# Part of the sample tokens' projection moved from the last-but-one attention tile into the last one

## The chip, the cores and the metric

The kernel runs on one core of a Trainium2 chip. The metric is the device time of one execution in microseconds. In the profile PE is TensorE, DVE VectorE, ACT ScalarE, POOL GpSimd and SP the engine that issues most transfers.

## The reference

One layer of a decoder trunk is computed for a prompt of 1024 tokens and for 64 sample tokens (8 sequences of 8). Only its first part matters here:

```python
xn = rmsnorm(x, norm_attn_g)
h = xn @ w_in
a, b, q, k, v, ga, gb = jnp.split(h, SPLITS, axis=-1)
q = rmsnorm(q.reshape(lead + (N_KV_HEADS, GQA_GROUP, HEAD_DIM)), q_norm_g)
k = rmsnorm(k.reshape(lead + (N_KV_HEADS, HEAD_DIM)), k_norm_g)
s = jnp.einsum('...qkgd,...skd->...qskg', q, k).astype(jnp.float32) * (HEAD_DIM ** -0.5)
# bias and window mask, softmax with a sink per head, then
o = jnp.einsum('...qskg,...skd->...qkgd', p.astype(v.dtype), v)
```

Behind it come a gated causal convolution, the merging of the two branches and a mixture of experts, which the change does not touch.

## The kernel before

The attention phase works on tiles of 128 tokens: tiles 0 to 7 (`NT` = 8) are the prompt, tile 8 is the sample tokens' rows. For each tile q, k and v are 1536 columns of the projection, made in three **pieces** of 512 columns. A piece is 24 products of 128x512 (eight chunks of the inner dimension by three products of 16-bit halves), issued as two **half pieces** of 12, all into the one PSUM bank `psP`. Tile t's attention and the projection of tile t+2 share TensorE: `tile(t)` there places the six half pieces of t+2 between the attention's own steps, so the six of tile 8 stand in tile 6. The last attention tile, tile 7, has nothing left to project; `last_tile` puts runs of products in these places whose output nobody reads (`keep_warm`, L700), 63 in all.

Each engine's order is written out by hand, and engines meet only by semaphores. For one tile:

- TensorE turns q and k (L637, L642), makes four groups of scores (L657), turns the four groups of probabilities (`turn_p`, L679) and multiplies them with the values (`values`, psO, 24 short products each). `turn_o` (L666) turns the output of the tile before.
- VectorE splits turned blocks into a high and a low half (`split_qkv` L468 to L474, `low_p` L463), makes logits (`logits`, L481 to L490), denominators (L498, L501) and the normalised output (`output`, L507). For the tile to come it sums the squares (`mean_squares`, L442, L444) and, once GpSimd has the inverse roots, norms q and k (`norms`, four instructions from L448 to L458).
- ScalarE takes each piece out of PSUM (`piece`, L319), squares it (`squares`, L325, L326), writes high halves (L334, L391) and makes the exponentials (`exps`, L345, L348).
- GpSimd computes the inverse roots of 20 columns (`root`, L262) as soon as `mean_squares` has counted up.
- SP waits until all 27 pieces are multiplied (L231), then loads what the next phase needs first (L233 to L235).

The places in question: `tile` and `last_tile` of TensorE, `tile` of ScalarE, and `tile` of VectorE, in which `mean_squares(t + 1)` stands behind `split_qkv(t)` and `norms(t + 1)` behind `low_p(2)`. In TensorE's and VectorE's code the middle tiles are loops, written once.

Of the kernel before, what the change touches and what calls it, by code (L numbers as in the profile page):

```python
# [28 lines left out]
NT = SEQ // P  # L29
TT = NT + 1  # L30
# [61 lines left out]
def attention_phase(nc, sem, g, A):  # L92

    with ExitStack() as c:
# [70 lines left out]
        proj_done, proj_free = sem("a_proj"), sem("a_proj_free")  # L165
# [130 lines left out]
        def _(act):  # L296
# [44 lines left out]
            def exps(t, grp, lo):  # L341
                n, s = 4 * t + grp, grp % 2
                act.wait_ge(ntop_done, n + 1)
                for r in range(GQ):
                    act.activation(prob[:, s, r, lo:], prob[:, s, r, lo:], ACT.Exp, bias=ntop[:, s, r:r + 1],  # L345
                                   accum_out=den[:, s, r:r + 1]).then_inc(exp_done, 1)
                act.wait_ge(sk_done, n + 1)
                act.activation(esk[:, s], sk[:, s], ACT.Exp).then_inc(esk_done, 1)  # L348
# [36 lines left out]
            def turned_p(t, grp, first):  # L385

                if not first or grp > 1:
                    act.wait_ge(o_done, 4 * t + grp - 1)
                n = GQ if first else KC
                act.wait_ge(T_done, use_p(t, grp) + 1)  # L390
                act.activation(pT_h[:, grp % 2, 0:n], psT[:, 0:n], ACT.Copy, scale=S_X).then_inc(T_high, 1)  # L391

            def tile(t, first=False, last=False):
                lo = P if first else 0
                split_qkv(t)
                if not first:
                    turned(g.oT_h[:, :, ds((t - 1) * P, P)], use_o(t))
                exps(t, 0, lo)
                if not last:
                    piece(t + 2, 0)  # L400
                turned_p(t, 0, first)
                exps(t, 1, lo)
                turned_p(t, 1, first)
                exps(t, 2, lo)
                if not last:
                    piece(t + 2, 1)
                turned_p(t, 2, first)
                exps(t, 3, lo)
                turned_p(t, 3, first)
                if not last:  # L410
                    piece(t + 2, 2)
                    squares(t + 2)

            tile(0, first=True)
            with act.Fori(1, NT - 1) as t:
                tile(t)
            tile(NT - 1, last=True)
            turned(g.oT_h[:, :, (NT - 1) * P:NT * P], use_q(NT))

        @block.vector  # L420
        def _(dve):
# [17 lines left out]
            def mean_squares(t):  # L439

                dve.wait_ge(sq_done, t + 1)
                dve.tensor_reduce(ss[:], sq[:].rearrange("p (h d) -> p h d", d=HD), AX.X, ALU.add).then_inc(ss_done, 1)  # L442
                dve.wait_ge(ss_done, t + 1)
                dve.tensor_scalar(ms[:], ss[:], 1.0 / HD, EPS, ALU.mult, ALU.add).then_inc(ms_done, 1)  # L444

            def norms(t):
                dve.wait_ge(rs_done, t + 1)
                dve.tensor_tensor(qn[:].rearrange("p (h d) -> p h d", d=HD),  # L448
                                  slot(qkv, t)[:, 0:D].rearrange("p (h d) -> p h d", d=HD),
                                  rs[:, 0:NH].unsqueeze(2).to_broadcast([P, NH, HD]), ALU.mult).then_inc(qn_done, 1)  # L450
                dve.tensor_tensor(slot(kn, t).rearrange("p (h d) -> p h d", d=HD),
                                  slot(qkv, t)[:, D:D + KVW].rearrange("p (h d) -> p h d", d=HD),
                                  rs[:, NH:].unsqueeze(2).to_broadcast([P, NKV, HD]), ALU.mult).then_inc(qn_done, 1)
                dve.wait_ge(qn_done, 2 * t + 2)
                dve.tensor_tensor(slot(kn, t).rearrange("p (h d) -> p h d", d=HD), slot(kn, t).rearrange("p (h d) -> p h d", d=HD),
                                  gk[:].unsqueeze(1).to_broadcast([P, NKV, HD]), ALU.mult).then_inc(kn_done, 1)
                dve.wait_ge(kn_done, t + 1)
                dve.tensor_scalar(k2[:], slot(kn, t).rearrange("p (h d) -> p h d", d=HD).unsqueeze(2)  # L458
                                  .to_broadcast([P, NKV, 2, HD]), 1.0, None, ALU.mult).then_inc(k2_done, 1)
# [88 lines left out]
            dve.memset(g.oT_h[:, :, T:TP], 0.0).then_inc(setup_done, 1)  # L548
            dve.memset(g.oT_l[:, :, T:TP], 0.0).then_inc(setup_done, 1)

            def tile(t, first):
                lo = P if first else 0
                n = GQ if first else KC

                def low_p(grp):
                    if not first or grp > 1:
                        dve.wait_ge(o_done, 4 * t + grp - 1)
                    low_turned(pT_l[:, grp % 2, 0:n], pT_h[:, grp % 2, 0:n], use_p(t, grp))

                split_qkv(t)  # L560
                mean_squares(t + 1)
                logits(t, 0, lo)
                if not first:
                    low_turned(g.oT_l[:, :, ds((t - 1) * P, P)], g.oT_h[:, :, ds((t - 1) * P, P)], use_o(t))
                logits(t, 1, lo)
                denominator(t, 0)
                low_p(0)
                logits(t, 2, lo)
                output(t, 0)
                denominator(t, 1)  # L570
                low_p(1)
                logits(t, 3, lo)
                output(t, 1)
                denominator(t, 2)
                low_p(2)
                norms(t + 1)
                output(t, 2)
                denominator(t, 3)
                low_p(3)
                output(t, 3)  # L580
# [1 line left out]
            dve.wait_ge(bias_ld, 16 * (P // COPIES))  # L582
            dve.wait_ge(setup_done, 4)
            tile(0, True)
            with dve.Fori(1, NT) as t:
                tile(t, False)

            low_turned(g.oT_l[:, :, (NT - 1) * P:NT * P], g.oT_h[:, :, (NT - 1) * P:NT * P], use_q(NT))
            dve.wait_ge(kn_done, TT)
# [4 lines left out]
        def _(pe):  # L594
# [26 lines left out]
            def half_piece(t, nb, half):  # L621

                if half == 0:
                    pe.wait_ge(proj_free, 3 * t + nb)
                cols = slice(nb * 512, (nb + 1) * 512)
                for k in range(half * KC // 2, (half + 1) * KC // 2):
                    last = mm3(pe, psP[:], (g.xnT_h[:, k, ds(t * P, P)], g.xnT_l[:, k, ds(t * P, P)]),
                               (w_h[:, k, cols], w_l[:, k, cols]), k == 0, k == KC - 1)
                if half:
                    last.then_inc(proj_done, 1)  # L630
# [68 lines left out]
                for i in range(n):  # L699
                    pe.matmul(psP[:], g.xnT_h[:, i % KC, 0:P], g.xnT_h[:, i % KC, 0:512], start=True, stop=True)  # L700

            def tile(t, odd, first=False):
                turn_qk(t)
                half_piece(t + 2, 0, 0)
                if not first:
                    turn_o(t)
                scores(t, odd, 0, first)
                scores(t, odd, 1, first)
                half_piece(t + 2, 0, 1)
                scores(t, odd, 2, first)  # L710
                turn_p(t, 0, first)
                half_piece(t + 2, 1, 0)
                values(t, 0, first)
                turn_p(t, 1, first)
                scores(t, odd, 3, first)
                half_piece(t + 2, 1, 1)
                turn_p(t, 2, first)
                values(t, 1, first)
                half_piece(t + 2, 2, 0)
                turn_p(t, 3, first)  # L720
                values(t, 2, first)
                half_piece(t + 2, 2, 1)
                values(t, 3, first)

            def last_tile(t, odd):
                pe.wait_ge(proj_free, 3 * TT)
                turn_qk(t)
                keep_warm(10)
                turn_o(t)
                scores(t, odd, 0, False)  # L730
                scores(t, odd, 1, False)
                scores(t, odd, 2, False)
                keep_warm(12)
                turn_p(t, 0, False)
                keep_warm(11)
                values(t, 0, False)
                turn_p(t, 1, False)
                scores(t, odd, 3, False)
                keep_warm(9)
                turn_p(t, 2, False)  # L740
                values(t, 1, False)
                keep_warm(9)
                turn_p(t, 3, False)
                values(t, 2, False)
                keep_warm(9)
                values(t, 3, False)
                keep_warm(3)
# [22 lines left out]
            pe.wait_ge(proj_free, 6)  # L770
            pe.wait_ge(xT_free, TT)
            tile(0, 0, first=True)
            with pe.Fori(0, NT // 2 - 1) as u:
                tile(2 * u + 1, 1)
                tile(2 * u + 2, 0)
            last_tile(NT - 1, 1)

            pe.wait_ge(T_free, use_q(NT))
# [1967 lines left out]
```

## Time and profile before

| | |
|---|---|
| time, median of 3 runs | 1358.18 us (1357.13 to 1359.23) |
| the profiled execution's own time | 1356.3 us |
| its span | 1354.7 us |
| busy TensorE / VectorE / ScalarE / GpSimd | 92% / 79% / 52% / 21% |
| attention tile 7 and what ends the phase | about 265 to 299 us |

The span runs from the first to the last instruction that the profiler saw; 1.6 us of the execution lie around it. The share of busy time is an average over phases. What this change is worth is read from the stretch between 238 and 307 us, which holds the last two attention tiles and the start of the convolution phase.

### The profile page before, as it was taken

The numbers are of one execution on the slowest core, as the hardware profiler recorded it, in microseconds if no ns is written. First come the engines' busy times: TensorE is split into PE (matmuls) and PEld (weight loads), VectorE is DVE, ScalarE is ACT, GpSimd is POOL, SyncE is SP. The second block draws the span as 40 slices with busy tenths as digits, with TensorE's granted clock in tenths as the row PEclk, the third lists the DMA queues.
The fourth block names the chain that finished last, engine by engine and source line by source line (L and its number), as shares of the span: only waits on it lengthen the run. The fifth ranks groups of instructions, "written<-read, shape, count | busy, mean of one in ns | idle before, by whom it ended". The sixth has DMA issues, their size and how long they took to land. (4 is left out here: it accounts for less than half of the span.)

```text
span 1354.7 us, 23771 instructions
## 1 busy us (share of the span) xinstructions
PE 1250.4 (92%) x8852; PEld 737.1 (54%) x8852; DVE 1074.4 (79%) x1303; ACT 703.2 (52%) x1159; POOL 279.6 (21%) x280
## 2 busy tenths in 40 slices
PE   5899999989999999999999999999969999787875
PEld 2456666646666666666655666645535555343432
DVE  5678888875869999999997766537578999777773
ACT  5656666645333542344233744323117988667673
POOL 1282111110000110011000000001342666432223
PEclk9999999999799999999999999999979999999998
DMA  8700000112213442344222155285787899999962
GB/s 330 160 10 1 0 0 0 68 62 64 72 32 120 104 104 81 85 119 118 62 86 65 48 193 194 98 324 171 285 312 263 305 342 365 318 333 326 337 240 41
DMA packets 53072, 211.20 MB, mean 156 GB/s; under 512 B 14561, under 2 KB 15777, under 8 KB 40417
## 3 DMA queue, kind: packets, MB, share of 16 engines
q1 hardware_dynamic: 31888, 156.94, 31.8%
q0 software_dynamic: 18672, 44.42, 13.8%
q10 hardware_dynamic: 2448, 8.98, 1.7%
q8 instruction: 42, 0.69, 0.2%
q14 instruction: 22, 0.17, 0.0%
HBM read 180.97 MB, written 39.72 MB: 163 GB/s over the span
## 5 line engine op out<-in xcount | busy, mean ns | idle before, releaser
L1327 DVE SCALAR_TENSOR_TENSOR big<-c_region,c_taps,big 128x1024 f32<-128x1024 f32 (+1 forms) x120 | 153.1, 1276 | 4.2 <-ACT caT L1024 4.2
L72 PE MATMUL c_psb<-xnT,w_taken 128*128 128x364 f16 x456 | 145.3, 319 | 0.0
L73 PE MATMUL c_psb<-xnT,w_taken 128*128 128x364 f16 x456 | 145.2, 318 | 0.0
L74 PE MATMUL c_psb<-xnT,f_w_l 128*128 128x364 f16 x456 | 145.1, 318 | 0.0
L1327 DVE SCALAR_TENSOR_TENSOR caT<-c_region,c_taps,caT 128x1024 f32<-128x1024 f32 x112 | 142.9, 1276 | 0.0
L72 PE MATMUL o_psH<-e_gu,big 128*128 128x512 f16 x256 | 97.1, 379 | 2.4 <-issue 1.5
L72 PE MATMUL c_psa<-xnT,w_taken 128*128 128x364 f16 x312 | 99.1, 318 | 0.0
L74 PE MATMUL c_psa<-xnT,f_w_l 128*128 128x364 f16 x312 | 99.0, 317 | 0.0
L73 PE MATMUL c_psa<-xnT,w_taken 128*128 128x364 f16 x312 | 99.0, 317 | 0.0
L74 PE MATMUL o_psH<-e_gu,big 128*128 128x512 f16 x256 | 97.0, 379 | 0.0
L73 PE MATMUL o_psH<-e_gu,big 128*128 128x512 f16 x256 | 97.0, 379 | 0.0
L2331 DVE SCALAR_TENSOR_TENSOR e_gu<-e_gu 128x2048 f16<-128x2048 f32 x34 | 77.7, 2289 | 18.2 <-ACT e_gu L2065 18.2
L2003 POOL DMA_INDIRECT y_all<-o_hn,e_idx_y x29 | 69.3, 2391 | 84.0 <-ACT o_hn L2092 68.2
L2065 ACT ACTIVATE e_gu<-e_gu 128x2048 f16<-128x2048 f32 x34 | 64.8, 1910 | 22.7 <-DMA e_gu<-w_gu 22.6
L345 ACT ACTIVATE big<-big,a_ntop 128x256 f32<-128x256 f32 (+1 forms) x128 | 61.5, 483 | 24.9 <-DVE a_ntop L487 24.9
L72 PE MATMUL a_psP<-big,xnT 128*128 128x512 f16 x176 | 66.9, 380 | 0.0
L73 PE MATMUL a_psP<-w_taken,xnT 128*128 128x512 f16 x176 | 66.7, 379 | 0.0
L74 PE MATMUL a_psP<-big,xnT 128*128 128x512 f16 x176 | 66.7, 379 | 0.0
L262 POOL TENSOR_TENSOR a_rs<-a_ms,neg_half 128x20 f32<-128x20 f32 x9 | 31.8, 3537 | 165.7 <-DVE a_ms L444 165.7
L958 POOL DMA_DIRECT2D sc_prompt<-c_region x8 | 4.6, 573 | 287.8 <-DVE c_region L1238 287.8
L1222 DVE SCALAR_TENSOR_TENSOR f_w_l<-w_taken 128x1024 f16<-128x1024 f32 (+1 forms) x48 | 57.7, 1216 | 7.7 <-ACT w_taken L1002 7.6
L1002 ACT ACTIVATE w_taken<-w_taken 128x1024 f16<-128x1024 f32 (+1 forms) x48 | 49.5, 1050 | 24.7 <-PE c_psa L74 13.9
(388 smaller groups left out, 3423.0 us busy)
## 6 DMA issues: line engine op xcount, KB each, us to landing
e_gu<-w_gu SPq DMA_DIRECT2D x34, 1024.0 KB, 23.6
w_taken<-w_feat SPq DMA_DIRECT2D x48, 512.0 KB, 4.0
e_d<-w_dn SPq DMA_DIRECT2D x17, 1024.0 KB, 22.4
xnT<-w_gu SPq DMA_DIRECT2D x14, 1024.0 KB, 30.4
big<-w_gu SPq DMA_DIRECT2D x14, 1024.0 KB, 32.9
c_region<-gates POOLq DMA_DIRECT2D x8, 1092.0 KB, 5.9
xnT<-w_dn SPq DMA_DIRECT2D x7, 1024.0 KB, 29.3
big<-w_dn SPq DMA_DIRECT2D x7, 1024.0 KB, 30.0
```

Of the source, the lines that this page charges most:

```text
L72: pe.matmul(out, stat[0], mov[0], start=start, stop=False)
L73: pe.matmul(out, stat[0], mov[1], start=False, stop=False)
L74: return pe.matmul(out, stat[1], mov[0], start=False, stop=stop)
L262: pool.tensor_tensor(rs[:], ms[:], g.neg_half[:, 0:NH + NKV], ALU.pow).then_inc(rs_done, 1)
L345: act.activation(prob[:, s, r, lo:], prob[:, s, r, lo:], ACT.Exp, bias=ntop[:, s, r:r + 1], accum_out=den[:, s, r:r + 1]).then_inc(exp_don ...
L958: pool.dma_start(A["sc_prompt"][ds(k * P, P), :], glu[:, p, SEQ:SEQ + HIST].rearrange("p a n -> p (a n)")).then_inc(hist_ps, 16)
L1002: act.activation(w_h[:, pos], slot32(n).rearrange("p (k m) -> p k m", k=KC), ACT.Copy, scale=S_W).then_inc(w_high, 1)
L1222: dve.scalar_tensor_tensor(w_l[:, pos], slot32(n).rearrange("p (k m) -> p k m", k=KC), S_W, w_h[:, pos], op0=ALU.mult, op1=ALU.subtract).t ...
L1327: dve.scalar_tensor_tensor(y_j, glu[:, p, j:j + SEQ], tap, y_j, op0=ALU.mult, op1=ALU.add).then_inc(tap_done, 1)
L2003: pool.indirect_dma_start(out=A["y_all"], out_offset=bass.IndirectOffsetOnAxis(ap=idx_y[:, p:p + 1], axis=0), in_=y_o[:, p], in_offset=Non ...
L2065: act.activation(gu_h[:, p, halves[half]], gu32[f][:, halves[half]], ACT.Copy, scale=S_W).then_inc(gu_high[half], 1)
L2331: dve.scalar_tensor_tensor(gu_l[:, p, halves[half]], gu32[load[0]][:, halves[half]], S_W, gu_h[:, p, halves[half]], op0=ALU.mult, op1=ALU. ...
```

## The change

Of the six half pieces of tile 8, tile 6 keeps four. The last piece (k and v columns) moves into tile 7, where its two halves take the places of two runs of `keep_warm`. In tile 6 runs of 5 and 7 unread products stand where the two halves stood; a later run in tile 7 shrinks from 9 to 7. ScalarE takes the last piece out and squares it in tile 7, between the second group's exponentials and that group's high half. VectorE's `mean_squares(8)` moves in tile 7 from behind `split_qkv` to just ahead of `norms(8)`. Loops are one step shorter, with the odd tiles written out.

```diff
@@ ScalarE
-            def tile(t, first=False, last=False):
+            def tile(t, first=False, pieces=3):
...
                 exps(t, 1, lo)
+                if pieces == 1:
+                    piece(t + 1, 2)
+                    squares(t + 1)
                 turned_p(t, 1, first)
...
-                if not last:
+                if pieces > 2:
                     piece(t + 2, 2)
                     squares(t + 2)
...
-            with act.Fori(1, NT - 1) as t:
+            with act.Fori(1, NT - 2) as t:
                 tile(t)
-            tile(NT - 1, last=True)
+            tile(NT - 2, pieces=2)
+            tile(NT - 1, pieces=1)
@@ VectorE
                 split_qkv(t)
-                mean_squares(t + 1)
+                if not last:
+                    mean_squares(t + 1)
...
                 low_p(2)
+                if last:
+                    mean_squares(t + 1)
                 norms(t + 1)
@@ TensorE, tile
-                half_piece(t + 2, 2, 0)
+                if pieces == 3:
+                    half_piece(t + 2, 2, 0)
+                else:
+                    pe.wait_ge(proj_free, 3 * TT - 1)
+                    keep_warm(5)
                 turn_p(t, 3, first)
                 values(t, 2, first)
-                half_piece(t + 2, 2, 1)
+                if pieces == 3:
+                    half_piece(t + 2, 2, 1)
+                else:
+                    keep_warm(7)
                 values(t, 3, first)
@@ TensorE, last_tile
-                pe.wait_ge(proj_free, 3 * TT)
                 turn_qk(t)
...
                 scores(t, odd, 1, False)
+                half_piece(t + 1, 2, 0)
                 scores(t, odd, 2, False)
-                keep_warm(12)
                 turn_p(t, 0, False)
-                keep_warm(11)
+                half_piece(t + 1, 2, 1)
                 values(t, 0, False)
                 turn_p(t, 1, False)
                 scores(t, odd, 3, False)
-                keep_warm(9)
+                pe.wait_ge(proj_free, 3 * TT)
+                keep_warm(7)
                 turn_p(t, 2, False)
```

VectorE near the end of tile 7, before (these rows are the body of the loop, of which tile 7 is the last pass; lines here are those of the kernel before):

```order
L463 SCALAR_TENSOR_TENSOR a_pT_l<-a_psT,a_pT_h 128x1024 [waits a_T_high]
L448 ISA [waits a_rs]
L448 TENSOR_TENSOR c_gate<-qkv,a_rs 128x1024
L451 ISA
L451 TENSOR_TENSOR a_kn<-qkv,a_rs 128x256
L454 ISA
L455 TENSOR_TENSOR a_kn<-a_kn,a_gk 128x256 [waits a_qn]
L458 TENSOR_SCALAR a_k<-a_kn 128x512 [waits a_kn]
```

The same place after (tile 7 is written out; the lines of the changed kernel are four higher here):

```order
L467 SCALAR_TENSOR_TENSOR a_pT_l<-a_psT,a_pT_h 128x1024 [waits a_T_high,a_o]
L446 TENSOR_REDUCE a_ss<-a_sq 128x20 [waits a_sq]
L448 TENSOR_SCALAR a_ms<-a_ss 128x20 [waits a_ss]
L452 TENSOR_TENSOR c_gate<-qkv,a_rs 128x1024 [waits a_rs]
L455 TENSOR_TENSOR a_kn<-qkv,a_rs 128x256
L459 TENSOR_TENSOR a_kn<-a_kn,a_gk 128x256 [waits a_qn]
L462 TENSOR_SCALAR a_k<-a_kn 128x512 [waits a_kn]
```

The reduction and the mean moved in between `low_p(2)` and the instruction that waits for the roots `a_rs`; in tile 7 they no longer stand ahead of the first logits.

ScalarE in tile 7 behind the second group's exponentials, before:

```order
L345 ACTIVATE big,a_den<-big,a_ntop 128x256 [waits a_ntop]
L345 ACTIVATE big,a_den<-big,a_ntop 128x256 x3
L348 ACTIVATE a_esk<-a_sk 128x4 [waits a_sk]
L391 ACTIVATE a_pT_h<-a_psT 128x1024 [waits a_T,a_o]
L345 ACTIVATE big,a_den<-big,a_ntop 128x256 [waits a_ntop]
```

And after:

```order
L348 ACTIVATE a_esk<-a_sk 128x4 [waits a_sk]
L319 ACTIVATE qkv<-a_psP 128x512 [waits a_proj]
L325 ACTIVATE a_sq<-qkv 128x1024 [waits a_proj_free,a_ss]
L326 ACTIVATE a_sq<-qkv 128x256
L391 ACTIVATE a_pT_h<-a_psT 128x1024 [waits a_T,a_o]
L345 ACTIVATE big,a_den<-big,a_ntop 128x256 [waits a_ntop]
```

Three instructions came in ahead of the high half of group 1 (L391); they left the end of tile 6.

## Rows read from the trace of the kernel before

**Rows 1.** VectorE in a stretch: its length, busy time, TensorE clock, DMA share, GB/s.

```profile
268.00:292.90 24.90, 24.14 (x41) 1.00 0.29 108
```

**Rows 2.** VectorE in time, end of tile 6, start of 7: start us, length us, idle before.

```profile
264.82 0.42 DVE L507 SCALAR_TENSOR_TENSOR a_o<-a_psO,a_rden 128x256 f32<-128x256 f32 x1 [1.25 <-PE a_psO L74]
...
269.45 1.48 DVE L442 TENSOR_REDUCE a_ss<-a_sq 128x20 f32<-128x1280 f32 x1
270.97 0.17 DVE L444 TENSOR_SCALAR a_ms<-a_ss 128x20 f32<-128x20 f32 x1
271.08 1.23 DVE L481 SCALAR_TENSOR_TENSOR big<-a_psS,a_bias 128x1024 f32<-128x1024 f32 x1
```

**Rows 3.** VectorE in time, the second half of tile 7.

```profile
282.97 1.23 DVE L463 SCALAR_TENSOR_TENSOR a_pT_l<-a_psT,a_pT_h 128x1024 f16<-128x1024 f32 x1
...
287.52 1.23 DVE L463 SCALAR_TENSOR_TENSOR a_pT_l<-a_psT,a_pT_h 128x1024 f16<-128x1024 f32 x1
288.66 1.22 DVE L448 TENSOR_TENSOR c_gate<-qkv,a_rs 128x1024 f32<-128x1024 f32 x1
...
291.66 1.22 DVE L463 SCALAR_TENSOR_TENSOR a_pT_l<-a_psT,a_pT_h 128x1024 f16<-128x1024 f32 x1
...
296.65 1.23 DVE L463 SCALAR_TENSOR_TENSOR oT_l<-a_psT,oT_h 128x1024 f16<-128x1024 f32 x1 [2.30 <-ACT oT_h L330]
```

**Rows 4.** GpSimd in time: a root of one column, and tile 8's of 20.

```profile
58.12 0.54 POOL L247 TENSOR_TENSOR n_rstd<-n_ms,neg_half 128x1 f32<-128x1 f32 x1
...
271.22 3.53 POOL L262 TENSOR_TENSOR a_rs<-a_ms,neg_half 128x20 f32<-128x20 f32 x1 [25.77 <-DVE a_ms L444]
```

**Rows 5.** VectorE in time, where it waits for GpSimd before the tiles begin.

```profile
58.70 1.28 DVE L426 SCALAR_TENSOR_TENSOR oT_l<-oT_h,n_rstd,oT_l 128x1024 f32<-128x1024 f32 x1 [2.98 <-POOL n_rstd L247]
```

**Rows 6.** ScalarE in time: the last piece's exit, q's high half, tile 7's high half.

```profile
264.15 0.60 ACT L319 ACTIVATE qkv<-a_psP 128x512 f32 x1 [2.36 <-PE a_psP L74]
...
266.20 1.09 ACT L334 ACTIVATE a_qT_h<-a_psT,gq 128x1024 f16<-128x1024 f32 x1
...
281.58 1.02 ACT L391 ACTIVATE a_pT_h<-a_psT 128x1024 f16<-128x1024 f32 x1 [1.34 <-PE a_psT L679]
```

**Rows 7.** One group of scores (L657) alone on TensorE: length, PE and weight loads busy.

```profile
244.60:245.50 0.90, 0.84 (x24) 0.67 (x24) 1.00 0.00 0
```

**Rows 8.** TensorE in time, in tile 7.

```profile
268.67 1.09 PE L666 MATMUL a_psT<-ident,a_o 128*128 128x128 f32 x8 [0.18 <-DVE a_qT_l L468]
...
274.66 1.24 PE L700 MATMUL a_psP<-xnT 128*128 128x512 f16 x5
...
284.71 1.06 PE L679 MATMUL a_psT<-ident,big 128*128 128x128 f32 x8 [0.40 <-ACT big L345]
...
292.95 0.20 PE L72 MATMUL a_psO<-a_v_h,a_pT_h 128*128 128x64 f16 x1 [0.21 <-DVE a_pT_l L463]
...
294.50 1.06 PE L781 MATMUL a_psT<-ident,a_o 128*128 128x128 f32 x8
```

**Rows 9.** All engines in stretches: length, PE, PEld, DVE, ACT, POOL busy, clock, DMA, GB/s.

```profile
295.60:299.20 3.60, 0.00 (x0) 0.00 (x0) 1.63 (x3) 1.02 (x1) 0.00 (x0) 1.00 0.00 0
299.50:306.10 6.60, 6.60 (x31) 3.68 (x32) 3.44 (x9) 4.18 (x6) 0.97 (x1) 0.50 0.37 79
...
708.90:711.30 2.40, 0.00 (x0) 0.00 (x0) 2.40 (x3) 1.01 (x1) 0.00 (x0) 1.00 0.00 0
712.40:715.60 3.20, 3.20 (x5) 1.16 (x4) 2.31 (x2) 0.00 (x0) 0.00 (x0) 0.50 0.60 164
```

**Rows 10.** TensorE in time at the lower clock: unread products, and eight turned blocks.

```profile
301.73 3.60 PE L1586 MATMUL c_psb<-xnT 128*128 128x512 f16 x8
...
992.73 1.97 PE L2461 MATMUL o_psT<-ident,o_hn 128*128 128x128 f32 x8 [2.12 <-DVE o_hn L2176]
```

**Rows 11.** SP's load of the next phase's first weights; all engines in a stretch behind it.

```profile
264.05 1.31 SPq L233 DMA_DIRECT2D w_taken<-w_feat  x3
...
276.00:280.00 4.00, 3.73 (x29) 2.18 (x30) 3.84 (x8) 2.83 (x9) 0.00 (x0) 1.00 0.01 2
```

More of the change, by code:

```diff
@@ L398, in tile @@
                 exps(t, 0, lo)
-                if not last:
+                if pieces > 1:
                     piece(t + 2, 0)
@@ L402, in tile @@
                 exps(t, 1, lo)
+                if pieces == 1:
+                    piece(t + 1, 2)
+                    squares(t + 1)
                 turned_p(t, 1, first)
                 exps(t, 2, lo)
-                if not last:
+                if pieces > 1:
                     piece(t + 2, 1)
@@ L409, in tile @@
                 turned_p(t, 3, first)
-                if not last:
+                if pieces > 2:
                     piece(t + 2, 2)
@@ L549, in _, with tile @@
             dve.memset(g.oT_l[:, :, T:TP], 0.0).then_inc(setup_done, 1)
-            def tile(t, first):
+            def tile(t, first, last=False):
                 lo = P if first else 0
@@ L584, in _ @@
             tile(0, True)
-            with dve.Fori(1, NT) as t:
+            with dve.Fori(1, NT - 1) as t:
                 tile(t, False)
+            tile(NT - 1, False, True)
             low_turned(g.oT_l[:, :, (NT - 1) * P:NT * P], g.oT_h[:, :, (NT - 1) * P:NT * P], use_q(NT))
@@ L700, in keep_warm, with tile @@
                     pe.matmul(psP[:], g.xnT_h[:, i % KC, 0:P], g.xnT_h[:, i % KC, 0:512], start=True, stop=True)
-            def tile(t, odd, first=False):
+            def tile(t, odd, first=False, pieces=3):
                 turn_qk(t)
@@ L772, in _ @@
             tile(0, 0, first=True)
-            with pe.Fori(0, NT // 2 - 1) as u:
+            with pe.Fori(0, NT // 2 - 2) as u:
                 tile(2 * u + 1, 1)
                 tile(2 * u + 2, 0)
+            tile(NT - 3, 1)
+            tile(NT - 2, 0, pieces=2)
             last_tile(NT - 1, 1)
```

## The prediction, made blind

> **What bounds the kernel now.** The page comes first, for the shares by phase; the change lies in the last two attention tiles, so from there on the views are the timelines of single engines between 238 and 307 us and the busy time in stretches. The first question is which engine sets the length of an attention tile. VectorE does: in tile 7 it is busy 24.14 of 24.90 us [rows 1], and the gaps are those between dependent instructions. Outside that stretch it stops only at the end of a tile: in tile 6 it stood idle for 1.25 us, from 263.57 to 264.82, until TensorE had multiplied the last values [rows 2]. TensorE is nearly as busy by the profile, but in tile 7 63 of its products are unread fillers, and its own waits name VectorE and ScalarE: 0.18 us for q's low half at 268.67, 0.40 us for exponentials at 284.71, 0.21 us for the last low half at 292.95 [rows 8]. So a microsecond added to VectorE's row of work in tile 7 is one added to the phase; one taken from TensorE is not one gained.
>
> Behind the phase stands a barrier: TensorE has nothing from 295.60 to 299.20, and its clock then reads 0.50, the lower of its two levels (1.2 of 2.4 GHz), from 299.50 to 306.10 [rows 9]. No later phase starts at a fixed time, so what the attention phase loses or gains goes to the end in full.
>
> **The end of tile 6.** TensorE loses the two half pieces (24 products) and gets 12 unread ones. Five products take 1.24 us with a tail of 0.38 [rows 8], so 0.215 us each, 2.6 us a half piece. Only the run right ahead of `values(3)` counted, since its end was late for VectorE. The gain lies between nothing and the whole idle time of 1.25 us [rows 2]; most of that is the values themselves, and in tile 7 they start 0.07 us behind the low half (292.88 by [rows 3], 292.95 by [rows 8]). I take **-0.2**. ScalarE no longer takes out and squares the last piece here, which held it from 264.15 until q's high half at 266.20 [rows 6]; that high half can now follow the turning of q, some 0.3 us sooner: **-0.3**. So q's low half, k's and v's, and with them `turn_o`, come 0.5 us earlier: 268.2 for 268.67 [rows 8].
>
> **The head of tile 7.** `mean_squares(8)` leaves VectorE's row ahead of the first logits, which frees 271.08 - 269.45 = 1.63 us [rows 2]. Not all of it is gained, since the logits wait for the scores: `turn_o` at 268.2 with its 1.0, then a group of scores, 0.84 us [rows 7], end at 270.05. The logits start near 270.1 instead of 271.08 [rows 2]: **-1.0 in all** by now (both bounds: -0.5, if the scores are late, and -2.1, if they were never waited for). The half piece between the second and third group of scores takes 2.6 us in which TensorE had fillers.
>
> **The middle of tile 7.** ScalarE gets the last piece and the squares between the exponentials of group 1 and that group's high half. They take 2.05 us (264.15 to 266.20) [rows 6], and start when those exponentials end, at 279.2 on the new clock of events (2.4 us before the high half of 281.58, shifted by 1.0). They end at 281.25; the high half wanted 280.6. It ends at 282.3, and the low half starts there instead of 282.97 - 1.0 = 281.97 [rows 3]: **+0.3**. So -0.65 is left, and `low_p(2)` starts at 286.9 instead of 287.52. Queued behind ScalarE's new block are the exponentials of groups 2 and 3; TensorE's `turn_p(2)` followed the high half by 284.71 - 281.58 = 3.13 us [rows 6, 8], now at 284.4, just in time for VectorE.
>
> **The end of tile 7, the dear part.** VectorE now runs `mean_squares(8)` right behind `low_p(2)` and must then wait for GpSimd's roots, because `norms(8)` is the next instruction. Before, the roots were made from 271.22 to 274.75 [rows 4] and needed at 288.66 [rows 3], hidden 14 us deep under logits and low halves. Nothing covers them now. The reduction and mean cost 1.63 us [rows 2] and a latency of 0.1; the root of 20 columns takes 3.53 us [rows 4]; VectorE goes on 0.04 us behind such a root (58.12 + 0.54 against 58.70) and was held 2.98 us once by GpSimd already [rows 5, 4]. Together **+5.35**: the wait is 3.7 of it. VectorE's queue is in order, and behind the wait stand the norms, `output(2)`, the third denominator, `low_p(3)` and `output(3)`; TensorE's `values(3)` waits for the last low half, and the phase ends with it. From 288.66 on everything comes at -0.65 + 5.35 = **+4.7**.
>
> Of the root's price the Trainium skill would make something else: GPSIMD Engine Reference, section 3.1, gives some 2.6 cycles per element at 1.2 GHz for a two-input elementwise addition, which for 20 columns would be an estimated 0.04 us beside a fixed part, so that the wait would shrink to that fixed part. The trace contradicts it for this power: 3.53 us for 20 columns and 0.54 us for one [rows 4], 0.16 us per further column. The row decides.
>
> **TensorE's clock.** While VectorE waits, TensorE has nothing between its last full run, ended near 292.5, and `values(3)` at 297.6: about 5 us. An idle stretch of 2.40 us (708.90 to 711.30) was already followed by the lower clock [rows 9]. So the last values, three fillers and eight turned blocks should run at it or partly so. From the values' first to the turning took 294.50 - 292.95 = 1.55 us and the turning 1.06 [rows 8]; at the lower clock eight such blocks took 1.97, and eight fillers 3.60, 0.43 each [rows 10]. That is +0.9 for the turning, +0.65 for three fillers and up to +0.5 for the values: 2.05 in full, 0.9 if the clock falls late, nothing if it holds. I take **+1.7**. The next phase began at the lower clock before too, so that costs nothing new; where the clock rises again may move by a microsecond or so either way.
>
> The Trainium skill (TensorE: Matmul & The Clock Gate, Part 4) says that transposes don't count as activity for the clock. The trace is in line with it, since the clock stayed at 0.50 through the transposes that open the phase at 299.50 [rows 9]. By that rule tile 7's stretch of turned blocks and a wait around 283 to 286 us might cost the clock too; that is in the fourth case below.
>
> **The load.** SP's wait for piece 27 ends with `half_piece(8, 2, 1)` at 278.6 instead of 264.05. The load was done by 276 to 280 (DMA share 0.01) [rows 11]; moved by 14.6 us it ends at 290 to 295, ahead of the next phase at about 306. It is hidden; if it weren't, each microsecond beyond the barrier would count in full.
>
> **The sum.** -0.2 - 0.3 - 0.5 + 0.35 + 5.35 + 1.7 = **+6.4 us**. Against the profiled execution's 1356.3 us (span 1354.7 and 1.6 around it) that is 1362.7. The median shown stands 1.9 above that execution, so I forecast **1364.6 us**.
>
> **The rivals.**
> *The roots are hidden* (chance 0.07). The wait would have to be near nothing, because a root is cheap or VectorE has slack. Then -0.65 + 1.7 for the reduction is left, +1.0, or -0.65 if the reduction is hidden as well: 1357.5 to 1359.2. Against it: the root of tile 8 itself took 3.53 us [rows 4], started right behind its mean [rows 2], and VectorE is full. The rate of the Trainium skill's page above would make this case.
> *TensorE sets both tiles* (0.03, faster). Then the 12 products fewer in tile 6 are a gain of 12 x 0.215 = 2.6 us, one more in tile 7 brings 0.2, and VectorE's stall falls into slack: 1355.4. It decides if VectorE's slack before the last low half exceeds 4.7 us. For it speaks only TensorE's high share; against it the 24.14 of 24.90 us [rows 1].
> *More is lost on the clock* (0.10). It falls in tile 7 before `turn_p(2)`: that turning (+0.9) and 24 values (+0.5) reach VectorE late since it has no slack there, and the recovery in the next phase comes later by up to 2 us of half speed, +1.0. Together with the sum above +8.8: about 1367 to 1369.
> *My case* holds 0.80, its own range 1362 to 1367.
>
> **How the numbers follow.** A measurement tells about 0.2% (2.7 us) from no change. Slower than that: my case and the dearer one, less a little for a clock that holds and a fuller gain at the head: 0.89. Within: the hidden roots and that remainder, 0.08. Faster: 0.03. The low end goes by +4.7 without the clock and the head's gain at 2.1 instead of 1.0: +3.6 and thus 1361.8; the high end is the dearer case at 1368.
>
> **What would show it.** Right: VectorE idle for 3.7 us ahead of the first norm (L452) in tile 7, released by GpSimd's `a_rs`; the first logits of tile 7 about 1.0 us earlier than before; the last low half 4.7 later; a clock of 0.50 before the barrier; TensorE's first transpose of the next phase near 305.9. Wrong: a root of tile 8 done before VectorE needs it, a first norm within a microsecond of 288, or TensorE as the releaser of that place.

## The result, and the profile after

The changed kernel took 1363.42 us (median of 7 runs, 1361.67 to 1364.24), the kernel before beside it 1357.21 (7 runs, 1356.25 to 1359.23): a ratio of 1.0041, with a 95% interval of 1.0029 to 1.0052. It is slower, by some 5.6 us of 1357 (0.0041 times that; the ratio goes by all runs, and the two medians are 6.2 us apart). The forecast was 1364.6 us, with a range of 1361.8 to 1368.

The profiled execution's span is 1360.0 us. The page's shares hardly differ from before:

```profile
PE 1250.9 (92%) x8839; PEld 737.5 (54%) x8839; DVE 1074.9 (79%) x1303; ACT 703.1 (52%) x1159; POOL 276.0 (20%) x280
```

TensorE has 13 products fewer (8839 for 8852) and VectorE as many as before: the loss can't be read here. It can be read in VectorE's timeline of tile 7. The columns are start, length, and in brackets the idle time before and what ended it; these rows answer to [rows 2, 3].

```profile
265.78 0.42 DVE L511 SCALAR_TENSOR_TENSOR a_o<-a_psO,a_rden 128x256 f32<-128x256 f32 x1 [1.04 <-PE a_psO L74]
...
271.01 1.23 DVE L485 SCALAR_TENSOR_TENSOR big<-a_psS,a_bias 128x1024 f32<-128x1024 f32 x1 [1.03 <-PE a_psS L665]
...
283.13 1.22 DVE L467 SCALAR_TENSOR_TENSOR a_pT_l<-a_psT,a_pT_h 128x1024 f16<-128x1024 f32 x1
...
287.68 1.21 DVE L467 SCALAR_TENSOR_TENSOR a_pT_l<-a_psT,a_pT_h 128x1024 f16<-128x1024 f32 x1
288.80 1.48 DVE L446 TENSOR_REDUCE a_ss<-a_sq 128x20 f32<-128x1280 f32 x1
290.31 0.18 DVE L448 TENSOR_SCALAR a_ms<-a_ss 128x20 f32<-128x20 f32 x1
294.13 1.23 DVE L452 TENSOR_TENSOR c_gate<-qkv,a_rs 128x1024 f32<-128x1024 f32 x1 [3.64 <-POOL a_rs L262]
...
297.14 1.21 DVE L467 SCALAR_TENSOR_TENSOR a_pT_l<-a_psT,a_pT_h 128x1024 f16<-128x1024 f32 x1
299.98 0.42 DVE L511 SCALAR_TENSOR_TENSOR a_o<-a_psO,a_rden 128x256 f32<-128x256 f32 x1 [1.62 <-PE a_psO L74]
303.19 1.23 DVE L467 SCALAR_TENSOR_TENSOR oT_l<-a_psT,oT_h 128x1024 f16<-128x1024 f32 x1 [2.78 <-ACT oT_h L330]
```

GpSimd's root of tile 8 (timeline of GpSimd) fills the wait exactly:

```profile
290.57 3.53 POOL L262 TENSOR_TENSOR a_rs<-a_ms,neg_half 128x20 f32<-128x20 f32 x1 [43.97 <-DVE a_ms L448]
```

The reader is to see three things: the wait of 3.64 us ahead of the first norm with GpSimd as its releaser, which stands in no row of before; the reduction at 288.80 right ahead of it; and the longer gaps at 299.98 (1.62 us for 1.04 before) and 303.19 (2.78 for 2.30).

An absolute start can't be compared between the two traces, because the changed kernel's start-up happened to run about a microsecond late before anything changed. So the comparison counts from VectorE's first low half of tile 6. In the timelines of before and after that is:

```profile
238.02 1.28 DVE L468 SCALAR_TENSOR_TENSOR a_qT_l<-a_psT,gq,a_qT_h 128x1024 f16<-128x1024 f32 x1 [2.08 <-ACT a_qT_h L334]
```

```profile
239.17 1.28 DVE L472 SCALAR_TENSOR_TENSOR a_qT_l<-a_psT,gq,a_qT_h 128x1024 f16<-128x1024 f32 x1 [2.07 <-ACT a_qT_h L334]
```

Each entry below is a start in the timeline less 238.02 or 239.17 (or the same row of another kernel):

| start of, us from the first low half of tile 6 | before | after | difference |
|---|---|---|---|
| q's low half, tile 7 | 29.30 | 28.59 | -0.71 |
| first logits, tile 7 | 33.06 | 31.84 | -1.22 |
| low half of group 2 | 49.50 | 48.51 | -0.99 |
| first norm of tile 8 | 50.64 | 54.96 | +4.32 |
| last low half | 53.64 | 57.97 | +4.33 |
| last output | 55.91 | 60.81 | +4.90 |
| low half of the last turned output | 58.63 | 64.02 | +5.39 |
| next phase, TensorE | 61.47 | 66.84 | +5.37 |
| first product of the next phase | 68.52 | 73.22 | +4.70 |
| end of the span | 1116.68 | 1120.83 | +4.15 |

TensorE's side of the end of tile 7 (timeline), beside [rows 8]:

```profile
298.41 0.23 PE L72 MATMUL a_psO<-a_v_h,a_pT_h 128*128 128x64 f16 x1 [5.28 <-DVE a_pT_l L467]
...
299.68 1.47 PE L708 MATMUL a_psP<-xnT 128*128 128x512 f16 x3
300.94 1.15 PE L798 MATMUL a_psT<-ident,a_o 128*128 128x128 f32 x8
...
306.01 1.88 PE L1539 MATMUL c_psm<-ident,c_gate 64*64 64x64 f32 x16 [3.92 <-PEq L2634]
```

TensorE stood idle for 5.28 us, where it was 0.21 before. The view by stretches (length; PE, PEld, DVE, ACT, POOL busy; clock; DMA share; GB/s) has its clock:

```profile
293.20:298.30 5.10, 0.00 (x0) 0.00 (x0) 4.06 (x8) 0.00 (x0) 0.90 (x1) 0.95 0.02 3
298.40:300.30 1.90, 1.89 (x26) 1.56 (x27) 0.32 (x1) 0.00 (x0) 0.00 (x0) 0.50 0.00 0
```

The last values run at 0.50, the lower of the two levels (1.2 GHz); from the values to the turning it is 298.41 to 300.94, 2.53 us for 1.55 before. The turning itself took 1.15 us, nearly its 1.06 of before, so in this execution the clock came back about when it began.

SP's load and its queue (timeline of SP) moved as far as the last piece did, and in the stretch above at 293.20 the DMA share is down to 0.02:

```profile
279.63 1.31 SPq L233 DMA_DIRECT2D w_taken<-w_feat  x3
```

### The profile page after: what moved, and what is told of

It reads as the page before. It is cut to its first block and busy times, and to the rows that moved or that the text cites. A ratio compares the mean times of both kernels' runs of the same rounds, so it can differ in the third digit from the quotient of the medians.

```text
span 1360.0 us, 23642 instructions
## 1 busy us (share of the span) xinstructions
PE 1250.9 (92%) x8839; PEld 737.5 (54%) x8839; DVE 1074.9 (79%) x1303; ACT 703.1 (52%) x1159; POOL 276.0 (20%) x280
## 5 line engine op out<-in xcount | busy, mean ns | idle before, releaser
L74 PE MATMUL c_psb<-xnT,f_w_l 128*128 128x364 f16 x456 | 145.7, 320 | 0.0
L72 PE MATMUL o_psH<-e_gu,big 128*128 128x512 f16 x256 | 98.6, 385 | 2.4 <-issue 1.5
L74 PE MATMUL c_psa<-xnT,f_w_l 128*128 128x364 f16 x312 | 99.0, 317 | 0.0
L73 PE MATMUL o_psH<-e_gu,big 128*128 128x512 f16 x256 | 98.3, 384 | 0.0
L74 PE MATMUL o_psH<-e_gu,big 128*128 128x512 f16 x256 | 98.0, 383 | 0.0
L74 PE MATMUL a_psP<-big,xnT 128*128 128x512 f16 x176 | 66.7, 379 | 0.0
```

The source lines that it names most:

```text
L72: pe.matmul(out, stat[0], mov[0], start=start, stop=False)
L73: pe.matmul(out, stat[0], mov[1], start=False, stop=False)
L74: return pe.matmul(out, stat[1], mov[0], start=False, stop=stop)
```

## The experiments

Theory: the root of tile 8, made when VectorE already needs it, costs some 4.3 us net of what the head of the tile gains, and TensorE's lower clock behind the wait about one more. Rivals: the moved piece itself (TensorE's and ScalarE's new order), and the longer code. Each diff is against the kernel that the text names.

**The reduction earlier.** Against the changed kernel, VectorE's tile:

```diff
                 low_p(1)
+                if last:
+                    mean_squares(t + 1)
                 logits(t, 3, lo)
...
                 low_p(2)
-                if last:
-                    mean_squares(t + 1)
                 norms(t + 1)
```

> The changed kernel with one move on VectorE: mean_squares(8) stands behind low_p(1) of tile 7, ahead of the fourth group's logits, instead of behind low_p(2). ScalarE's squares are done by then (282.03 us in the changed kernel's trace). Theory 'the uncovered root': the root of 3.53 us is made under logits(3) and low_p(2), VectorE's wait of 3.64 us ahead of the first norm goes, TensorE's idle time before the last values falls from 5.28 to about 1.7 us, so its clock holds until the barrier; 3.6 plus about 1 us less than the changed kernel, 0.7 us above the kernel before (the reduction's 1.63 still stands in VectorE's row). Rival 'the moved piece itself' (TensorE's order and ScalarE's three instructions in tile 7 cost the time): no change against the changed kernel, about +6 us against before. Rival 'the longer code' (loops written out): the same +6.

Measured: 1359.98 us (11 runs), 1.0018 times before (1.0008 to 1.0028). VectorE's timeline shows the first norm right behind the low half, with no wait:

```profile
288.78 1.21 DVE L467 SCALAR_TENSOR_TENSOR a_pT_l<-a_psT,a_pT_h 128x1024 f16<-128x1024 f32 x1
289.91 1.21 DVE L452 TENSOR_TENSOR c_gate<-qkv,a_rs 128x1024 f32<-128x1024 f32 x1
```

The next phase starts at 62.04 on the scale of the table, 4.80 sooner than in the changed kernel and 0.57 later than before (0.7 expected). One move on VectorE took back nine tenths of the loss in the phase (4.80 of 5.37), with the piece and the code as they were. The timed difference against before (+0.18%, some 2.4 us, 1.1 to 3.8 by the interval) is larger than the trace's 0.57. The end of the span in this profile is only 0.64 above before's, but the profiled execution (1357.64 us) was among the fastest of this kernel; where the other 1.8 us come from stays open.

**The reduction late, nothing else.** Against the kernel before, VectorE's tile, its last pass written out:

```diff
                 split_qkv(t)
-                mean_squares(t + 1)
+                if not last:
+                    mean_squares(t + 1)
...
                 low_p(2)
+                if last:
+                    mean_squares(t + 1)
                 norms(t + 1)
```

> The kernel before, with all six half pieces of tile 8 in tile 6, with one part of the change alone: in tile 7 mean_squares(8) stands behind low_p(2), right ahead of norms(8). Theory 'the uncovered root': the reduction's 1.63 us leave the head (0.5 us gained there, where the scores are then waited for), and stand with the root's 3.6 us at the end: about +4.8 us until the last low half, and about 1 us more by the lower clock, so +5 to +6 us against the kernel before, as much as the whole change. Rivals 'the moved piece' and 'the longer code' (VectorE's tile 7 is written out here too, TensorE's not): the piece stays where it was, so within 1 us of the kernel before.

Measured: 1365.81 us (5 runs), 1.0060 times before (1.0046 to 1.0074). VectorE:

```profile
295.18 1.23 DVE L448 TENSOR_TENSOR c_gate<-qkv,a_rs 128x1024 f32<-128x1024 f32 x1 [3.64 <-POOL a_rs L262]
```

The same wait of 3.64 us stands in a kernel whose projection is untouched; the last low half is at 58.44 (+4.80, as expected), the next phase at 68.08 (+6.61). Of the 6.61, 1.81 (6.61 - 4.80) are the clock, which here was at 0.50 through the turning too. The timed cost, some 8.1 us (6.2 to 10.0), is above the 5 to 6 expected, and what the trace's 6.61 leaves of it stays open. The part alone costs at least what the whole change costs. Both rivals fall with this run and the one above: neither the piece nor TensorE's longer code is needed for the loss.

**The norms last.** Against the changed kernel:

```diff
                 if last:
                     mean_squares(t + 1)
-                norms(t + 1)
+                else:
+                    norms(t + 1)
                 output(t, 2)
                 denominator(t, 3)
                 low_p(3)
                 output(t, 3)
+                if last:
+                    norms(t + 1)
```

> The changed kernel with norms(8) moved on VectorE from ahead of output(2) to behind output(3) of tile 7; mean_squares(8) stays behind low_p(2). Theory 'the uncovered root': the root then lies under the third output, the fourth denominator, the last low half and the last values; the four norms lie under the turning of the last output, where VectorE sat idle for 2.3 us before. 6 to 7 us less than the changed kernel and 0.5 to 1.2 us less than the kernel before. Rival 'the moved piece' or 'the longer code': at most 2.4 us (the norms' own time) less than the changed kernel, so still 3.5 us or more above before.

Measured: 1356.32 us (11 runs), 0.9985 times before (0.9975 to 0.9995). VectorE:

```profile
288.00 1.48 DVE L446 TENSOR_REDUCE a_ss<-a_sq 128x20 f32<-128x1280 f32 x1
289.51 0.18 DVE L448 TENSOR_SCALAR a_ms<-a_ss 128x20 f32<-128x20 f32 x1
290.49 0.42 DVE L511 SCALAR_TENSOR_TENSOR a_o<-a_psO,a_rden 128x256 f32<-128x256 f32 x1 [0.80 <-PE a_psO L74]
...
293.36 0.42 DVE L511 SCALAR_TENSOR_TENSOR a_o<-a_psO,a_rden 128x256 f32<-128x256 f32 x1 [1.04 <-PE a_psO L74]
293.70 1.21 DVE L452 TENSOR_TENSOR c_gate<-qkv,a_rs 128x1024 f32<-128x1024 f32 x1
...
296.09 1.22 DVE L467 SCALAR_TENSOR_TENSOR oT_l<-a_psT,oT_h 128x1024 f16<-128x1024 f32 x1
```

The root is covered, the reduction stands where VectorE still waits 0.80 us behind it, and the norms fill the gap ahead of the low half of the last turned output, which was 2.30 us before [rows 3]. The next phase starts at 60.70, 6.14 sooner than in the changed kernel and 0.77 sooner than before: once the wait is gone, the change and the norms' move together are a small gain. The first product of the next phase gains more, 66.13 for 68.52, since the clock stayed up into the phase's first transposes in this execution.

**TensorE kept busy through the wait.** Against the changed kernel, `last_tile`:

```diff
                 values(t, 2, False)
-                keep_warm(9)
+                keep_warm(32)
                 values(t, 3, False)
```

> The changed kernel with 32 instead of 9 unread products between the third and the fourth group's values of tile 7 (6.9 us at the higher clock), so that TensorE is not idle while VectorE waits for the root. VectorE's row is untouched. Theory 'the lower clock is the second term': the clock holds, the last values, three fillers and eight turned blocks run at 2.4 GHz, and the phase ends about 1 us sooner than in the changed kernel; VectorE's wait stays at 3.6 us and with it some 4.3 us of the loss. Rival 'all of it is the wait': no change against the changed kernel. If the clock term was as large as predicted, 1.7 us less.

Measured: 1361.83 us (7 runs), 1.0031 times before (1.0020 to 1.0043). VectorE's wait is still 3.64 us and the last low half still at 57.97, but TensorE's clock stays up (view by stretches):

```profile
293.20:298.30 5.10, 5.10 (x25) 2.17 (x23) 3.71 (x8) 0.00 (x0) 1.26 (x1) 1.00 0.00 0
298.40:302.00 3.60, 2.65 (x36) 1.77 (x35) 0.73 (x2) 0.58 (x1) 0.00 (x0) 1.00 0.00 0
```

The next phase starts at 65.78, 1.06 sooner than in the changed kernel, and 4.31 behind before. So in these profiles the second term is 1.06 us, and the wait's is the rest. The timed gain (1.0031 beside 1.0041) agrees in sign and size, but the two intervals overlap, so the timing alone doesn't show it.

**TensorE's load in tile 6 restored.** Against the changed kernel, `keep_warm(5)` and `keep_warm(7)` in `tile`:

```diff
-                    keep_warm(5)
+                    keep_warm(12)
...
-                    keep_warm(7)
+                    keep_warm(12)
```

> The changed kernel with 12 and 12 unread products in tile 6 in place of 5 and 7, so that TensorE has as much to do there as before the change. Tests the small term at the end of tile 6. Theory: the last values of tile 6 start 0.2 us later against VectorE's low half, and nothing else changes: within 0.3 us of the changed kernel. Rival 'TensorE sets tile 6': 12 products, 2.6 us, slower.

Measured: 1363.16 us (6 runs), 1.0039 times before (1.0026 to 1.0052), so it can't be told from the changed kernel. In TensorE's timeline the last values of tile 6 now follow the fillers directly and late:

```profile
262.11 2.75 PE L708 MATMUL a_psP<-xnT 128*128 128x512 f16 x12
264.70 0.19 PE L72 MATMUL a_psO<-a_v_h,a_pT_h 128*128 128x64 f16 x1
```

VectorE's low half ended at 264.36 there, so they start 0.34 late for 0.06 in the changed kernel (264.74 and 264.80): q's low half of tile 7 is at 28.88 for 28.59. The term is 0.29 us, not 2.6. The rest of this profile's difference (next phase at 67.91 for 66.84) is the clock: it was at 0.50 through the turning too.

**Both moves.** Against the changed kernel, the reduction behind `low_p(1)` and the norms behind `output(3)`:

```diff
                 low_p(1)
+                if last:
+                    mean_squares(t + 1)
                 logits(t, 3, lo)
...
                 low_p(2)
-                if last:
-                    mean_squares(t + 1)
-                norms(t + 1)
+                if not last:
+                    norms(t + 1)
...
                 output(t, 3)
+                if last:
+                    norms(t + 1)
```

> The changed kernel with both moves: mean_squares(8) behind low_p(1) and norms(8) behind output(3) of tile 7. If the root alone counts, this equals the kernel with the norms moved alone. My reading of the order says more: ahead of the fourth group's logits the reduction delays that group's exponentials and high half by 1.6 us, while behind low_p(2) VectorE would have waited for them anyway. So about 1.5 us more than with the norms moved alone, 0.5 to 1 us above the kernel before.

Measured: 1359.49 us (12 runs), 1.0015 times before (1.0006 to 1.0024). It is slower than the norms' move alone, as expected, and by more: the next phase starts at 63.32, 2.62 behind. VectorE's idle time ahead of `output(2)` is 2.72 us (`[2.72 <-PE a_psO L74]`) for 0.80. Of the 2.62, 1.6 is the delay of group 3 by the reduction; the other 1.0 is the clock, which fell behind a stretch in which TensorE waited 1.94 us for group 3's exponentials:

```profile
289.47:291.40 1.93, 0.00 (x1) 0.02 (x1) 1.60 (x4) 1.90 (x9) 0.73 (x1) 1.00 0.62 259
292.50:295.50 3.00, 3.00 (x29) 1.78 (x26) 1.63 (x4) 1.02 (x1) 0.00 (x0) 0.50 0.03 5
```

The nine fillers there took 3.22 us for 2.11 in the kernel with the norms' move, which is about that 1.0.

**The norms last, in the kernel before.** The same move of `norms` without the change's other parts; VectorE's last pass is written out, as in the changed kernel:

```diff
                 low_p(2)
-                norms(t + 1)
+                if not last:
+                    norms(t + 1)
...
                 output(t, 3)
+                if last:
+                    norms(t + 1)
```

> The kernel before with norms(8) moved behind output(3) of tile 7, projection untouched. Tells how much of a gain of the norms' move belongs to that move alone. The last low half can't start before ScalarE's high half of the fourth group ends (291.21 us in the trace of before), so it comes 0.4 us sooner than 291.66: 0.4 us less than before. If the norms' 2.4 us were gained in full, 2.4 less.

Measured: 1356.63 us (11 runs), 0.9995 times before (0.9986 to 1.0004): no difference that can be told. In the trace the last low half is at 53.34 (-0.30) and the next phase at 61.15 (-0.32). VectorE now waits where it worked (timeline):

```profile
293.75 0.42 DVE L507 SCALAR_TENSOR_TENSOR a_o<-a_psO,a_rden 128x256 f32<-128x256 f32 x1 [2.18 <-PE a_psO L74]
```

So the norms' move alone is worth little; it is worth 6.14 us where a root would be waited for. The run also shows that VectorE's written-out pass costs nothing that can be told. Against it, the kernel with the norms last under the change starts the next phase 0.45 us sooner (60.70 for 61.15); the timed intervals of the two overlap, so the gain by the rest of the change rests on the traces.

**A version that beats both.** The kernel with the norms last, and TensorE kept busy behind the last turning, up to the barrier:

```diff
             last.then_inc(T_done, 1)
+            keep_warm(14)
```

> The kernel with norms(8) behind output(3) of tile 7 (projection split as in the change), and 14 more unread products on TensorE behind the turning of the last output, 3.0 us that end about when VectorE's last copies do. TensorE's idle time ahead of the barrier falls from 3.9 to about 1 us. Theory: the clock holds into the next phase, whose first transposes and 12 fillers took 7.05 us to the first product at the lower clock in the trace of before; they take 4.7 us, bound by VectorE's first low half. 2 us less than the kernel with the norms' move alone, 3 to 4 us less than before. Rival: the transposes and small products at the phase's start let the clock fall anyway a little later; then at most 1 us less.

Measured: 1355.46 us (8 runs), 0.9979 times before (0.9968 to 0.9989), the lowest ratio of all, and clear of before, but its interval overlaps with that of the norms' move alone (0.9985): the 2 us expected between these two are not shown. TensorE (timeline):

```profile
295.39 3.19 PE L711 MATMUL a_psP<-xnT 128*128 128x512 f16 x14
299.75 1.05 PE L1543 MATMUL c_psm<-ident,c_gate 64*64 64x64 f32 x16 [1.18 <-PEq L2638]
300.64 0.38 PE L1546 MATMUL c_psa<-ident,w_taken 64*64 64x64 f32 x4
300.95 2.76 PE L1607 MATMUL c_psb<-xnT 128*128 128x512 f16 x12
304.40 0.33 PE L72 MATMUL c_psb<-xnT,w_taken 128*128 128x364 f16 x1 [0.68 <-DVE f_w_l L1243]
```

TensorE's idle time ahead of the barrier is 1.18 us for 3.92, its first 16 transposes take 1.05 for 1.88, and the first product comes 4.65 us behind the phase's start for 7.05 before, now waiting for VectorE's low half of the weights. It stands at 65.49, 3.03 sooner than before, though only 0.64 sooner than in the profile of the norms' move alone, where the clock had in part held by itself.

**The same fillers in the kernel before.** The same line added to the kernel before:

> The kernel before with the same 14 unread products behind the last turning alone. Tells what of the former run belongs to the clock at the barrier. Theory: 2.3 us less than before. Rival as there: at most 1 us less.

Measured: 1356.92 us (11 runs), 0.9987 times before (0.9978 to 0.9996), a small gain (some 1.8 us, 0.5 to 3.0 by the interval); the first product is at 66.40, 2.12 sooner (2.3 expected). The phase itself starts at 61.75, 0.28 later than before, because the fillers end a little behind VectorE.

**The changed kernel again.** No edit.

> The changed kernel itself, once more beside the others. Its profiled execution was the fastest of its runs. Expected 5 to 6.5 us above before on the same chip; in the trace VectorE waits 3.64 us for the root again, the next phase starts 5.4 us later after tile 6's first low half than in before, within 1 us for where the clock falls.

Measured: 1363.15 us (5 runs), 1.0041 times before (1.0027 to 1.0054), the first ratio again. The wait reads 3.65 us and the last low half is at 57.98. From there on the two profiles of one and the same kernel part: the next phase starts at 67.62, 0.78 later than in the first, since here the clock was low through the turning too. So the clock term is 1.04 us in the one (5.37 - 4.33) and 1.81 in the other (67.62 - 61.47 - 4.34).

## Why the prediction was right

By its own steps, with what they measured:

- *The end of tile 6*, -0.2 and -0.3: together -0.71. TensorE's part was 0.29 by the run with the load restored, the remaining 0.42 is put down to ScalarE's high half, which no longer waits behind the last piece's squares (with the load restored it started 0.45 us sooner than before).
- *The head of tile 7*, -1.0 in all: -1.22. The logits wait 1.03 us for the scores, as described; had the reduction's 1.63 been gained in full, it would have been -2.3.
- *The middle*, +0.35: the low half of group 2 stands at -0.99, so +0.23 (the sum took 0.35 where its own times give 0.33).
- *The root*, +5.35: from -0.99 to +4.32 it is +5.31. The wait is 3.64 for 3.7, its releaser `a_rs`. That it is the cause is shown by two runs that move the reduction or the norms alone, and by the one that puts the reduction late in the kernel before.
- *The clock*, +1.7 out of 0 to 2.05: 1.04 and 1.81 in two profiles of the changed kernel, nothing where TensorE was kept busy. The mechanism is shown; its size depends on when the clock falls and rises against the end of the phase, which differs between executions. The row that the prediction went by, the lower clock behind 2.40 us of idle time [rows 9], is no rule: see the last section.
- *The load*: hidden.
- *The next phase* was forecast to cost nothing new. The first product gave 0.67 back (+5.37 to +4.70) in the one profile, and 1.14 (+6.15 to +5.01) in the other.

The sum for the phase was +6.4; the profiles have +5.37 and +6.15 at the barrier, the timed ratio is worth 5.6. So the mechanism was right and the sum 0.3 to 1.0 us high. The forecast time is 1.2 us above the measured median; it started from 1358.18 for the kernel before, whose median beside the changed kernel came out at 1357.21. That the first transpose stands at 306.01 for the 305.9 forecast is luck: this trace runs 1.15 us late at tile 6, and on before's scale the row is at 304.86.

That the ends of the spans are only 4.15 us apart is mostly the clock further on, in two places. The first is a stretch at 0.50 that both traces have: 13.66 us long before (343.78 to 357.44) and 17.07 after (348.94 to 366.01), and the distance grows from +4.70 ahead of it to +6.21. In the second place TensorE stands idle for 2.57 us in both traces, up to 711.38 before and 718.74 after. From 712.40 to 715.60 the clock was at 0.50 before [rows 9], while after it never fell, and the distance shrinks from +6.21 to +4.52:

```profile
714.00:722.00 8.00, 5.43 (x23) 2.79 (x21) 8.00 (x7) 1.06 (x1) 0.00 (x0) 1.00 0.10 22
```

Of the rivals, *the roots are hidden* and *TensorE sets both tiles* fell: VectorE waits 3.64 us, and 12 products more in tile 6 leave the time where it was. *More is lost on the clock* did not happen in tile 7's middle in the changed kernel, where TensorE stood idle for 1.32 us ahead of `turn_p(2)`, but the kernel with both moves had such a fall, one group later, after 1.94 us ahead of `turn_p(3)`, so it was a fair case.

The estimate by the Trainium skill's rate (GPSIMD Engine Reference, section 3.1) was for an addition; this power took 3.53 us for 20 columns again, and the measurement decides. The prediction's sign on transposes, a clock of 0.50 through those that open the next phase, decides nothing: the unread products from 301.73 in the same stretch ran at 0.50 too [rows 9, 10].

## What to carry to other kernels

A result made by a slow helper engine must be asked for long before it is used: moving the request next to the use puts the helper's whole latency into the queue of the engine that waits, however few instructions moved. When the input can't be had earlier, move the use back instead, into a gap that the critical engine has anyway; the request can then stay late, and the rest of the change shows its gain. And read a wait together with what it does to TensorE: products that nobody reads, placed over the wait and up to the barrier, kept its clock in these traces, for 1 us within the phase and 2 more behind it.

## What the runs showed of the hardware

The length of an idle stretch alone doesn't tell whether TensorE's clock falls. In the kernel with both moves it fell after 1.94 us of idle time followed by eight transposes. The idle stretch of 2.57 us ahead of 711.38 in the trace of before stands in all 12 traces of this case, always followed by the same products: in four of them the clock fell (before, the reduction late alone, the load restored, the version that beats both), in eight it held. The fall cost about 1.7 us there. The same four are those in which the earlier stretch at the lower clock was 13.7 us long; in the other eight it was 17.1. Idle stretches of 1.45 and 1.32 us in the changed kernel and of 1.18 us ahead of the barrier were not followed by a fall. One and the same kernel had the clock back before the last turning in one profile and not in another, which moved its next phase by 0.78 us.

A run of 24 values of 64 columns, whose spacing was 0.03 us, took 298.41 to about 299.68 at the lower clock, 1.27 us for the 0.71 before (292.95 to 293.66): 1.8 times as long.
